# Layer ends of a two-layer mixture-of-experts trunk: row waits, the last gating, the order of the second LayerNorm and the output stores

**Profiler page.** One profiled execution on the slowest core, in us unless ns is written; L12 is line 12 of the kernel. 1 busy time (PEld: TensorE's weight loads), 2 busy tenths in 40 slices (PEclk: granted clock), 3 DMA queues, 4 the chain that ended last, 5 costly groups with the idle time before them and its releaser, 6 DMA issues.

```text
span 1164.8 us, 25786 instructions
## 1 busy us (share of the span) xinstructions
PE 1035.4 (89%) x10508; PEld 617.8 (53%) x10508; DVE 596.9 (51%) x1385; ACT 196.9 (17%) x479; POOL 172.3 (15%) x211
## 2 busy tenths in 40 slices
PE   4899999999997999999759999999999999577992
PEld 1555555375553655666435554565455566344661
DVE  5338899645542333433269991475573343121345
ACT  4221111101310000010040010363231000000002
POOL 1200000320020111112101000154012111101110
PEclk9999999999998999999979999799989999998997
DMA  9964967940689999984999969333089999999912
GB/s 306 402 239 165 370 219 289 380 137 1 250 307 391 390 390 391 391 327 169 390 398 335 406 249 366 118 92 90 0 307 323 386 387 389 393 398 396 390 61 97
DMA packets 114787, 334.41 MB, mean 287 GB/s; under 512 B 11648, under 2 KB 24384, under 8 KB 114208
## 3 DMA queue, kind: packets, MB, share of 16 engines
q1 hardware_dynamic: 91696, 300.69, 68.5%
q0 software_dynamic: 6224, 23.03, 5.6%
q10 hardware_dynamic: 16800, 9.72, 3.0%
HBM read 324.50 MB, written 20.45 MB: 296 GB/s over the span
## 4 chain that ended last, share of the span: by engine, by line
PE 66%; DMA 20%; DVE 7%; SPq 3%; ACT 2%; issue 1%; POOL 1%; ACTq 0%; DVEq 0%
PE bank L668 63%; DMA ring<-in_moe_w_down 14%; DMA ring<-in_hy_w_in 3%; DMA ring<-in_na_w_qkv 2%; SPq L447 1%; POOL P L650 1%; PE bank L1066 1%; SPq L464 1%; ACT x L1204 1%; DVE P L1828 1%; DVE hT L1585 1%; SPq L531 1%; DMA row_beta<-in_ln_b 1%; DVE st L1771 1%; DVE ring L1408 1%
## 5 line engine op out<-in xcount | busy, mean ns | idle before, releaser
L668 PE MATMUL bank<-ring,xgT 128*32 128x256 f32 x4224 | 251.3, 390 | 31.2 <-DMA ring<-in_moe_w_up 30.6
L668 PE MATMUL bank<-hT,ring 128*128 128x384 f32 x640 | 213.9, 498 | 10.3 <-DMA ring<-in_hy_w_in 5.3
L668 PEld LDWEIGHTS bank<-ring,xgT 128*32 128x32 f32 x4224 | 146.1, 112 | 118.0 <-issue 27.5
L1736 DVE TENSOR_TENSOR he<-sa,bank 128x128 f32<-128x128 f32 x66 | 19.0, 288 | 349.5 <-ACT sa L1262 349.5
L668 PEld LDWEIGHTS bank<-hT,ring 128*128 128x128 f32 x640 | 124.3, 195 | 98.6 <-issue 12.1
L629 POOL TENSOR_TENSOR yg<-ysb,gate_s 128x256 f32<-128x256 f32 x128 | 90.7, 729 | 412.6 <-ACT ysb L1267 412.6
L1408 DVE CUSTOM_DVE_ANT_0 ring<-ring,ring 128x1024 f32<-128x1024 f32 x120 | 146.9, 1224 | 4.8 <-PE bank L668 1.0
L668 PE MATMUL bank<-ring,heT 128*32 128x256 f32 x2112 | 130.8, 389 | 17.1 <-DMA ring<-in_moe_w_down 17.1
L668 PE MATMUL bank<-yg,ohT 32*128 32x256 f32 x1632 | 107.3, 391 | 3.2 <-DVE yg L1765 3.2
L668 PEld LDWEIGHTS bank<-ring,heT 128*32 128x32 f32 x2112 | 65.2, 111 | 73.2 <-issue 41.8
L668 PEld LDWEIGHTS bank<-yg,ohT 32*128 32x128 f32 x1632 | 74.6, 184 | 36.3 <-issue 27.5
(11 more groups left out here) (235 smaller groups left out, 997.5 us busy)
## 6 DMA issues: line engine op xcount, KB each, us to landing
ring<-in_moe_w_up SPq DMA_DIRECT2D x64, 2048.0 KB, 25.6
ring<-in_moe_w_down SPq DMA_DIRECT2D x32, 2048.0 KB, 25.2
ring<-in_k_ada SPq DMA_DIRECT2D x15, 2048.0 KB, 16.5
ring<-in_w_ada SPq DMA_DIRECT2D x9, 2048.0 KB, 12.8
ring<-in_hy_w_in SPq DMA_DIRECT2D x6, 2048.0 KB, 15.1
ring<-in_na_w_qkv SPq DMA_DIRECT2D x6, 2048.0 KB, 19.1
slots<-in_k_zero POOLq DMA_DIRECT2D x2, 5632.0 KB, 30.1
group_row<-slots ACTq DMA_DIRECT2D x264, 32.0 KB, 5.1
```

The costliest lines, as they stand in the source:

```text
L668: return nc.tensor.matmul(out, lhsT, rhs, start=first, stop=last)
L1736: v.tensor_tensor(he[:], sa[:], ps[0][:, 128:256], ALU.mult).then_inc(S["he_ready"], 1)
```

**Timings so far.**

- time, median of 3 runs: 1167.03 us (1163.09 to 1167.87)
- profiled execution: time, span: 1167.03 us, 1164.8 us
- busy: PE, DVE, ACT, POOL: 89%, 51%, 17%, 15% of the span
- chain that ended last: PE 66%, DMA 20%, DVE 7%, SPq 3%, ACT 2%
- DMA rate in slices 21 to 23 of 40 (582 to 670 us): 390, 398 and 335 GB/s
- DMA rate in the last two slices (1107 to 1165 us): 61 and 97 GB/s

**Computes.**

```python
for i in range(DEPTH):
    ...
    yp = _layer_norm(DEEPNORM_ALPHA * yp + gm_p * op, ln_g[i, 0], ln_b[i, 0])
    ys = _layer_norm(DEEPNORM_ALPHA * ys + gm_s * os_, ln_g[i, 0], ln_b[i, 0])
    moe = (moe_w_group[i], moe_b_group[i], moe_w_expert[i], moe_b_expert[i], moe_w_up[i], moe_w_down[i])
    fp = _hier_moe(_modulate(yp, sf_p, cf_p), *moe)
    fs = _hier_moe(_modulate(ys, sf_s, cf_s), *moe)
    yp = _layer_norm(DEEPNORM_ALPHA * yp + gf_p * fp, ln_g[i, 1], ln_b[i, 1])
    ys = _layer_norm(DEEPNORM_ALPHA * ys + gf_s * fs, ln_g[i, 1], ln_b[i, 1])

def _hier_moe(x, ...):
    ...                       # combine: (tokens, 16) weights, two experts per token
    y = jnp.zeros_like(t)
    for e in range(N_EXPERTS):
        a, b = jnp.split(t @ w_up[e], 2, axis=-1)
        y = y + combine[:, e:e + 1] * ((jax.nn.silu(a) * b) @ w_down[e])
```

**Patch.** The last block's gating moves from VectorE to GpSimd's loop. The wait for the last row loads moves from ScalarE (behind the normalization) to TensorE, ahead of the last `combine`. In the second LayerNorm of a layer the tiles are normalized one after the other, each with its own scale, and `center(2)` comes behind them; in layer 0 ScalarE also modulates the upper half of tile 0, ahead of tile 2's normalization. In layer 1 GpSimd applies gain and offset of tile 0, VectorE those of tiles 1 and 2; the stores go out in the order 1, 2, 0, each as one transfer of 512 KB. `whole_pairs(total)` is dropped: it made an even number of blocks odd, and leaves an odd one as it is.

```diff
@@ -357,8 +356,8 @@
         scaled = [sem(f"scaled{i}") for i in range(2)]
         bias_in = [sem(f"bias_in{i}") for i in range(3)]
         kv_out = sem("kv_out")
-        spread_ready, spread_evac, wk_ready, acc_ready, eye_ready, eps_ready = (
-            sem(n) for n in ("spread_ready", "spread_evac", "wk_ready", "acc_ready", "eye_ready", "eps_ready"))
+        spread_ready, spread_evac, wk_ready, acc_ready, eye_ready, affine_half, pool_ln, eps_ready = (
+            sem(n) for n in ("spread_ready", "spread_evac", "wk_ready", "acc_ready", "eye_ready", "affine_half", "pool_ln", "eps_ready"))
         y_out = sem("y_out")
         slots_cleared = [sem(f"slots_cleared{l}") for l in range(DEPTH)]
         slots = [nc.dram_tensor(f"slots{l}", [(MAX_BLOCKS + 4) * SLOT_TOK, D], f32).ap() for l in range(DEPTH)]
...
@@ -369,10 +368,6 @@
                 "he_ready", "heT_ready", "y_ready", "ysb_ready", "yg_ready", "ohk_ready", "ohT_ready", "srow_ready", "combined")})
 
         block = ctx.enter_context(nc.Block())
-
-        def whole_pairs(total):
-
-            return (total >> 1) * 2 + 1
 
         def acc_at(t, o):
 
...
@@ -450,7 +445,6 @@
             def load_biases():
 
                 sp.wait_ge(ln_done, TT * 2)
-                sp.wait_ge(rows_landed, 1)
                 for m in range(2 * PAIRS):
                     if m >= 3:
                         sp.wait_ge(max_ready, 2 * (PAIRS + m - 2))
...
@@ -547,15 +541,14 @@
             experts(1)
             rows_after_experts(1)
 
-            for t in range(2):
-                sp.wait_ge(ln_done, 3 * TT + t + 1)
-                dst = y_prompt[0] if t == 0 else y_sample[0, 0:128, :]
+            for t in (1, 2, 0):
+                if t == 0:
+                    sp.wait_ge(pool_ln, 1)
+                else:
+                    sp.wait_ge(ln_done, 3 * TT + t)
+                dst = y_prompt[0] if t == 0 else y_sample[0, (t - 1) * 128:t * 128, :]
                 sp.dma_start(dst, x[:, t, :]).then_inc(y_out, 16)
-            for h in range(2):
-                hs = slice(h * 512, (h + 1) * 512)
-                sp.wait_ge(ln_done, 3 * TT + 3 + h)
-                sp.dma_start(y_sample[0, 128:256, hs], x[:, 2, hs]).then_inc(y_out, 16)
-            sp.wait_ge(y_out, 64)
+            sp.wait_ge(y_out, 48)
 
 
         @block.gpsimd
...
@@ -622,8 +615,8 @@
                             in_=tok[:, t, :], in_offset=None).then_inc(S["slots_filled"], 16)
                 pool.wait_ge(nb_ready, l + 1)
                 pool.wait_ge(evacuated[G_AT[f"gf{l}"] % 8], G_AT[f"gf{l}"] // 8 + 1)
-                total = whole_pairs(pool.value_load(NBi[0:1, 32:33], min_val=EXPERTS, max_val=MAX_BLOCKS))
-                with pool.Fori(0, total - 1) as g:
+                total = pool.value_load(NBi[0:1, 32:33], min_val=EXPERTS, max_val=MAX_BLOCKS)
+                with pool.Fori(0, total) as g:
                     pool.wait_ge(S["ysb_ready"], g + 1)
                     for c in range(2):
                         nc.gpsimd.tensor_tensor(yg[:, c, :], ysb[:], gate_s[:, c, :], ALU.mult).then_inc(S["yg_ready"], 1)
...
@@ -639,7 +632,6 @@
             pool.dma_start(vctx[:].rearrange("t (h d) -> t h d", d=DH),
                            A["cache_v"][0, 0].rearrange("h t d -> t h d")).then_inc(att_in, 16)
             row_to_all(bv[:], A["na_b_qkv"][:, 2 * D:3 * D], D).then_inc(att_in, 16)
-            pool.wait_ge(rows_landed, 1)
             nc.gpsimd.memset(bm[:, :, :, SAMPLE:], 0.0).then_inc(pad_ready, 1)
             clear_slots(1)
 
...
@@ -654,6 +646,16 @@
             load_rows(1, A["na_b_out"])
             load_beta(1)
             moe_side(1)
+
+            def affine_last():
+
+                pool.wait_ge(rows_moe_in, 64)
+                pool.wait_ge(norm_done, 2 * TT * 3 + 2)
+                nc.gpsimd.tensor_tensor(x[:, 0, :], x[:, 0, :], rows_moe[:, 1, :], ALU.mult).then_inc(affine_half, 1)
+                pool.wait_ge(affine_half, 1)
+                nc.gpsimd.tensor_tensor(x[:, 0, :], x[:, 0, :], rows_moe[:, 2, :], ALU.add).then_inc(pool_ln, 1)
+
+            affine_last()
 
 
         @block.tensor
...
@@ -933,8 +935,7 @@
 
                     wup = [w_view(i0 + c, 4, 1024) for c in range(2)]
                     wd = w_view(i0 + 2, 4, 1024)
-                    groups = (0, nb) if e < EXPERTS - 1 else (0, whole_pairs(base + nb) - base)
-                    with pe.Fori(*groups) as b:
+                    with pe.Fori(0, nb) as b:
                         w1 = base + b + 1
                         pe.wait_ge(S["xgT_ready"], w1)
                         for k in range(KT):
...
@@ -986,10 +987,11 @@
                 for e in range(EXPERTS):
                     nb_next = expert(e, nb, total)
                     nb, total = nb_next, nb + total
-                total = whole_pairs(total)
 
                 pe.wait_ge(S["ohT_ready"], total + 1)
                 pe.wait_ge(S["yg_ready"], total * 2 + 2)
+                pe.wait_ge(S["rows0_in"], (total >> 1) * 64)
+                pe.wait_ge(S["rows1_in"], ((total + 1) >> 1) * 64)
                 combine(total * 2 + 1, True).then_inc(acc_ready, 1)
 
             project_out(0, yT)
...
@@ -1188,17 +1190,11 @@
 
             def normalize(n, t):
 
-                deviation(n, t)
-                center_tile(n, t)
-
-            def deviation(n, t):
-
                 act.wait_ge(var_ready, TT * n + t + 1)
                 nc.scalar.activation(sd[:, 0, t:t + 1], mv[:, t, 1:2], ACT.Sqrt, bias=credit[:, 7:8]).then_inc(sd_ready, 1)
-
-            def center_tile(n, t):
-
                 act.wait_ge(mean_ready, TT * n + t + 1)
+                if n % 2 == 1 and t == 0:
+                    act.wait_ge(var_ready, TT * n + 2)
                 spans = [(x[:, t, hs], hs) for hs in (slice(0, 512), slice(512, 1024))] if n % 2 == 0 else acc_spans(t)
                 for i, (src, cs) in enumerate(spans):
                     ins = nc.scalar.activation(x[:, t, cs], src, ACT.Identity, bias=sd[:, 2, t:t + 1], scale=sd[:, 0, t:t + 1])
...
@@ -1287,18 +1283,14 @@
 
                 nc.scalar.activation(sd[:, 1, 0:1], credit[:, 7:8], ACT.Sqrt)
                 act.wait_ge(acc_ready, l + 1)
-                deviation(2 * l + 1, 0)
-                deviation(2 * l + 1, 1)
-                center_tile(2 * l + 1, 0)
-                center_tile(2 * l + 1, 1)
-                deviation(2 * l + 1, 2)
-                center_tile(2 * l + 1, 2)
+                normalize(2 * l + 1, 0)
+                normalize(2 * l + 1, 1)
+                if l == 0:
+                    modulate_upper("xm1_0", 1, 0, 8, 0)
+                normalize(2 * l + 1, 2)
                 if l == 0:
                     modulate_upper("xm1_1", 1, 0, 8, 1)
                     modulate_upper("xm1_2", 1, 0, 8, 2)
-                act.wait_ge(S["rows0_in"], (total >> 1) * 64)
-                act.wait_ge(S["rows1_in"], ((total >> 1) + 1) * 64)
-                nc.scalar.activation(sd[:, 1, 0:1], credit[:, 7:8], ACT.Copy).then_inc(rows_landed, 1)
 
             act.wait_ge(eps_ready, 1)
             act.wait_ge(mod_ready, 2)
...
@@ -1575,15 +1567,14 @@
             def affine_b(t, beta):
                 v.tensor_tensor(x[:, t, :], x[:, t, :], beta, ALU.add).then_inc(ln_done, 1)
 
-            def modulate_lower(name, l, shift, scale, t, half=0):
-
-                g = G_AT[name] + half
+            def modulate_lower(name, l, shift, scale, t):
+
+                g = G_AT[name]
                 wait_group(dve, g)
                 c = COND[t]
                 for j in range(4):
-                    f = 4 * half + j
-                    last = v.tensor_scalar(hT[:, f, t * 128:(t + 1) * 128], ps[bank_of(g)][:, j * 128:(j + 1) * 128],
-                                           mod[l][:, scale + f, c:c + 1], mod[l][:, shift + f, c:c + 1], ALU.mult, ALU.add)
+                    last = v.tensor_scalar(hT[:, j, t * 128:(t + 1) * 128], ps[bank_of(g)][:, j * 128:(j + 1) * 128],
+                                           mod[l][:, scale + j, c:c + 1], mod[l][:, shift + j, c:c + 1], ALU.mult, ALU.add)
                 last.then_inc(evacuated[g % 8], 1)
 
             def add_logits(l, t):
...
@@ -1758,30 +1749,21 @@
                 with dve.Fori(total >> 1, (total + 1) >> 1) as i:
                     group(i * 2, S["rows1_in"], i * 64, group_row[1])
 
-                total = whole_pairs(total)
-                dve.wait_ge(S["ysb_ready"], total)
-                dve.wait_ge(S["yg_ready"], total * 2)
-                for c in range(2):
-                    v.tensor_tensor(yg[:, c, :], ysb[:], gate_s[:, c, :], ALU.mult).then_inc(S["yg_ready"], 1)
-
                 dve.wait_ge(acc_ready, l + 1)
                 for t in range(TT):
                     spans = acc_spans(t)
                     for i, (src, _) in enumerate(spans):
                         link(v.bn_stats(st[:, t, i, :], src))
                     spread_of(2 * l + 1, t, len(spans))
-                    if t == 1:
```

(19 more changed lines are left out.)

**Forecast.** It took weight transfers to set the time behind layer 0's tail, and layer 1's tail to count in full. Terms: +0.5 + 0.7 - 1.5 + 1.3 = +1.0 us, giving 1168.0 us, range 1164.0 to 1173.5.

**After the run.** Slower: a run takes 0.56% more time than it did.

The changed kernel takes 1174.19 us (median of 9 runs, 1170.08 to 1177.03) against 1167.03 us (9 runs, 1163.09 to 1171.24): the ratio is 1.0056, with a 95% interval of 1.0039 to 1.0075, so 4.6 to 8.8 us slower. The profiled execution has 1177.71 us and a span of 1175.5 us. It lies 3.5 us above the median, so not all of the 10.7 us between the two spans is the change; what follows measures from fixed points inside a trace. In the eight traces of this case the stretch ahead of layer 0's last result, whose work is the same in all of them, took 585.6 to 592.5 us, so a whole span can't be read as the price of a change.

What follows compares the result with a forecast made beforehand.

Steps and rivals of the forecast that it cites:

- Layer 0's growth is absorbed, all but 0.5 us: Layer 0's tail: 4.5 us of growth ends at a TensorE wait for a transfer with 22.22 us backlog; 0.5 us counted.
- The wait for the rows in layer 0, 3.5 us: Before layer 0's last combine: row loads leave about 1.4 us ahead, land 5.1 us after issue; TensorE waits some 3.5 us.
- The new order in layer 0, 1 us: Layer 0's second LayerNorm: ScalarE's modulation of tile 0 ahead of tile 2 adds about 1 us, an estimate.
- The last gating in layer 1, +0.7 us: Layer 1's tail: the last gating costs 1.46 us on GpSimd for 0.76 on VectorE, so +0.7 us.
- Passes taken from VectorE, -1.5 us: Layer 1's end: two of six affine passes leave VectorE, the last tile starts later; -1.5 us of the 2.4.
- The stores, +1.3 us: Kernel's end in layer 1: two transfers of 512 KB queued together in place of two of 256 KB, about +1.3 us.
- The number of blocks stays: Block loops of both layers: VectorE and ScalarE keep theirs, so dropping the rounding can only fit if totals are odd.
- The strongest way to slower: Layer 0's 4.5 us not absorbed, layer 1's rows holding its combine some 3 us: about 1175 us; slower overall had 0.17.

**Why the prediction was wrong.**

The main cause is layer 0's tail. The changed tail is 6.8 us longer (17.69 us from the last block's result to the first QKV matmul before, 24.51 after), and the QKV stage behind it takes up only about 4 us of that (138.04 us from the first QKV matmul to VectorE's first scaling of the attention's probabilities before, 133.84 after; with the same layer 0, two other executions had 135.44 and 136.20 us, so less to take up). What is left reaches the end: with all parts of the change in layer 0 only, the kernel took 1170.14 us against 1165.93, a ratio of 1.0028 (1.0005 to 1.0050). Layer 1's end adds 2.65 us in the trace (21.85 us from the last block's result to the end before, 24.50 after, and 24.52 with the change in layer 1 only). With the change in layer 1 only the ratio was 1.0014 (0.9991 to 1.0037), which by itself doesn't exclude zero. The two give 3.3 (0.0028 of 1166) + 2.65 = about 5.9 us; the measured 7.2 us have an interval of 4.6 to 8.8, and what the remaining 1.3 us are, if they are more than noise, stays open. The forecast had +0.5 us for each layer, so both were short, layer 0 by about 2.8 us and layer 1 by about 2.1.

The steps of the forecast, which put 1168.0 us with a range of 1164.0 to 1173.5:

- **Layer 0's growth is absorbed, all but 0.5 us: this step failed.** It read the 22.22 us that the chain of waits shows for a QKV weight piece as 22 us in which TensorE stands still. The row is the transfer's own time, from issue at 630.74 us to landing at 652.96. TensorE was busy for 15.00 of the 15.00 us from 629.72 on, and its waits list 2.1 us for that piece. The stretch around that wait ran at a granted clock of 0.86 on average, about 1.7 us more. The slack was therefore 3.8 us by these rows, and 1.6 to 4.2 us by the length of the QKV stage in three executions, not 22. Nor do the transfers run to a time of their own that a later tail could hide behind: the piece is issued some 24 us behind the first QKV matmul in both kernels (24.02 us before, 23.84 after), and what the later start gained was a shorter time under way, 19.6 us in place of 22.22 (19.1 in the kernel with layer 0 changed only).
- **The wait for the rows in layer 0, 3.5 us: right.** The last combine starts 4.77 us after the last block's result and not 1.32, which is 3.45 us more. The two terms behind the number were off and partly cancel: the last load was issued 2.4 us and not 1.4 us ahead of the combine's old place, and took 5.77 us and not 5.1. What the wait costs was not right: alone, on the kernel before, the wait made no difference that shows (1165.94 us against 1165.84), and taking it out of the changed kernel brought back about 5 us (ratio 1.0012 in place of 1.0056). In the traces the QKV stage made up for the wait alone (a tail of 21.79 us, a stage of 133.47) and was no shorter for the longer tail of the whole change (24.51 and 133.84): once the slack is used up, a longer tail is paid for.
- **The combine behind the wait was left out.** After 4.9 us of idling TensorE ran it at a granted clock of 0.50, so 2.98 us instead of 1.62: 1.36 us more.
- **The new order in layer 0, 1 us: mis-sized, 2.0 us** (14.75 us from the end of the combine to the first QKV matmul before, 16.76 after; a kernel with only the order changed has a tail of 19.69 us, 2.00 longer). Tile 2's scale waits in ScalarE's queue behind the normalization and modulation of earlier tiles. 3.45 + 1.36 + 2.01 are the 6.8 us.
- **The last gating in layer 1, +0.7 us: right.** The combine starts 0.82 us later after the last result (2.14 against 1.32).
- **Passes taken from VectorE, -1.5 us: failed, it gave nothing.** From the start of the last combine to the end of VectorE's last pass it is 18.00 us after and 18.06 before. Two passes less are 2.44 us; the new order alone made the stretch 0.76 us longer (18.82), about what the forecast had set aside for it, and the rest went to a term that it left out. VectorE's first pass over tile 1 took 2.85 us beside GpSimd's pass over tile 0, and 1.22 us otherwise: 1.63 us lost. A kernel that changed only the end of layer 1 shows the two engines taking turns, the pass that came second ending about its own length after the first (3.21 us for GpSimd's 2.34, 3.25 for VectorE's 1.22). The Trainium skill's page "SBUF — State Buffer", section "Who interferes with whom", says this of a VectorE instruction with two SBUF inputs against a GpSimd instruction that reads SBUF: the one that comes second blocks until the first ends. The trace agrees, as VectorE's pass ends 1.08 us after GpSimd's (1167.48 against 1166.40), which is about one pass of its own.
- **The stores, +1.3 us: right in kind, 1.9 us in size.** From VectorE's last pass to the end of the span it is 4.36 us, and was 2.47. GpSimd was done with tile 0 at 1166.40 us, but that tile's store stands last in SyncE's order and was issued at 1171.55, behind VectorE's last pass; no run stored tile 0 first.
- **The number of blocks stays: right.** Both traces have 66 activations of `ysb`.

The strongest way to slower that the forecast named, layer 0's growth not being absorbed, came about in part, and the time given for it, 1175 us, is close to the measured 1174.19. That closeness is largely luck. Its reason, weight loads that wait for buffers freed later, shows in the issue of the piece (638.47 us in place of 630.74) and is not what cost the time: the piece landed in time, and TensorE waits for no QKV piece in the trace after. What can't shrink there is TensorE's own work, a QKV stage of 133.5 us or more in all eight traces. The story also had layer 1's rows holding its combine for 3 us; in the trace after, that combine waits for the gating.

**What to carry to other kernels.**

A transfer's row in the chain of waits tells how long it was under way, not how long an engine stood; slack is read from the waiting engine's own idle time, here 2.1 us and not 22, with some 1.7 us more lost to the lower clock beside it. Slack is spent once: the wait for the rows and the new order showed no cost when each was put in alone (+0.1 and -1.2 us by medians), and together with the gating on GpSimd they cost about 3 us in layer 0, so price such changes as a sum against the stage's slack. Before passes go from VectorE to GpSimd, see which VectorE passes with two inputs in SBUF will run beside them.

**What the runs showed of the hardware.**

A wait of TensorE can cost twice, in itself and in the matmuls behind it. The same 24 matmuls took 1.58 us after idle times of 1.46, 2.35 and 2.68 us, and 2.64 to 2.94 us after 2.02 to 2.15 and 4.2 to 5.1 us; the windows show granted clocks of 1.00 for the former and 0.50 to 0.57 for the latter. In these runs the length of the wait alone did not decide between about 2.0 and 2.7 us. A 32 KB row load that landed in 1.6 to 1.8 us with the DMA queues nearly empty (layer 1) held TensorE until 5.77 us after its issue where the weights moved at about 400 GB/s (layer 0).
